# Hybrid decoder layer: transposes of the memory result and of attention results 0 to 6 by DMA in place of TensorE

## What was changed

`ymem` is stored to DRAM as it is, with the tokens on the rows; `ym5` is later filled from it by one DMA transpose of 1024 x 512 bf16. Each `yb` of the query tiles 0 to 6 is turned by one DMA transpose of 128 x 1024 bf16 from SBUF to SBUF, issued by SyncE ahead of the next `gt` load. The tile 7 stays with TensorE. The waits follow.

```diff
 # slots: no Y slot for g = 0 to 6 any more
-                if (i, cg, part) == (3, 0, 3):
-                    out.append(("Y", g))
...
-def ybank(g):
-    return (GI[("V", 2 * g + 3, 3, 0)] if g < NJ - 1 else GI[("W", 6, 1)]) + 1
+YBANK = GI[("W", 6, 1)] + 1
...
-    ymscr = nc.dram_tensor("ymscr", [128, 4, 1024], BF16, kind="Internal").ap()
+    ymscr = nc.dram_tensor("ymscr", [NJ, 128, 512], BF16, kind="Internal").ap()
...
 # first part, slots
-                if 1 <= i < 5:
-                    for j in (2 * i - 2, 2 * i - 1):
-                        put("ymt", None, j, 0)
 # p2_tensor
-                        if kind == "ymt":
-                            if t == 0:
-                                e.wait_ge(s_ym, 32)
-                            for hh in range(4):
-                                inst = e.transpose(out=pm_[:].bitcast(BF16)[:, hh * 128:(hh + 1) * 128], in_=ymem[:, t, hh * 128:(hh + 1) * 128], identity=ident[:])
-                        elif kind == "lm":
+                        if kind == "lm":
 # p2_scalar
                         if k == 12:
-                            e.wait_ge(d_yms, 16)
+                            e.wait_ge(s_mex, 16)
...
                         if ct == 0:
                             e.wait_ge(s_ym, 32)
+                            e.dma_start(out=ymscr.rearrange("j p c -> p j c"), in_=ymem[:]).then_inc(d_yms, 16)
...
-                            inst = e.copy(out=ymT[:, :, t * 128:(t + 1) * 128], in_=pm_[:].bitcast(BF16)[:, 0:512].rearrange("p (h t) -> p h t", t=128))
-                        if kind == "ymt" and t == NJ - 1:
-                            e.wait_ge(*ev_of[mi])
-                            e.dma_start(out=ymscr, in_=ymT[:]).then_inc(d_yms, 16)
 # p4_sync
+                def turn_y(g):
+                    e.wait_ge(s_y, 8 * g + 8)
+                    e.dma_start_transpose(out=qT[:, :, g * 128:(g + 1) * 128], in_=yb[:].rearrange("p h d -> p (h d)")).then_inc(d_yt, 16)
+
...
                         if g >= 1:
-                            e.wait_ge(s_y, 8 * g)
+                            turn_y(g - 1)
                         e.dma_start(out=gt[:], in_=gscr[g].rearrange("p (h d) -> p h d", d=128)).then_inc(d_gt, 16)
-                e.wait_ge(s_y, 8 * 7)
+                turn_y(NJ - 2)
                 e.dma_start(out=gt[:], in_=gscr[7].rearrange("p (h d) -> p h d", d=128)).then_inc(d_gt, 16)
...
                 e.dma_start(out=yc5[:], in_=ycscr).then_inc(d_y5, 16)
-                e.dma_start(out=ym5[:], in_=ymscr).then_inc(d_y5, 16)
+                e.wait_ge(d_yms, 16)
+                e.dma_start_transpose(out=ym5[:], in_=ymscr.rearrange("j p c -> (j p) c")).then_inc(d_y5, 16)
 # p4_gpsimd
-                e.wait_ge(s_omm, nacc("ymt"))
+                e.wait_ge(d_yms, 16)
                 e.memset(V[0][:], 1.0).then_inc(s_init, 1)
 # p4_tensor
-                                if (i, cg) == (3, 1) and n >= 3 and n % 2 == 1:
-                                    e.wait_ge(s_yev, (n - 3) // 2 + 1)
...
                                     e.wait_ge(d_y5, 32)
+                                    e.wait_ge(d_yt, 16 * (NJ - 1))
...
 # p4_vector, YD slot
                                 if g >= 1:
-                                    e.wait_ge(s_ytr, g)
+                                    e.wait_ge(d_yt, 16 * g)
```

More of the change, by code:

```diff
@@ L343, in build_nc @@
             mqT = at("mqT_1", [128, 4, 1024], BF16, A_WK + 20480)
-            ymT = at("ymT_1", [128, 4, 1024], BF16, A_WK + 20480)
             mkT = at("mkT_1", [128, 4, 256], BF16, A_P)
@@ L845, in p2_scalar @@
                             inst = e.activation(out=gfs[GB[gi]][:, t, :], in_=pm_[:, 0:GW], func=AF.Silu)
-                        elif kind == "mg":
+                        else:
                             inst = e.activation(out=gmem[:, t, gi * GW:(gi + 1) * GW], in_=pm_[:, 0:GW], func=AF.Silu)
-                        else:
-                            inst = e.copy(out=ymT[:, :, t * 128:(t + 1) * 128], in_=pm_[:].bitcast(BF16)[:, 0:512].rearrange("p (h t) -> p h t", t=128))
                         inst.then_inc(s_oevA, 1)
@@ L1053, in build_nc @@
             d_xo = [sem(f"d_xo{i}") for i in range(3)]
-            d_fg, d_y5 = sem("d_fg"), sem("d_y5")
+            d_fg, d_y5, d_yt = sem("d_fg"), sem("d_y5"), sem("d_yt")
             d_out = [sem("d_out0"), sem("d_out1")]
@@ L1265, in p4_tensor @@
                                 if (j, ncg) == (6, 2):
-                                    e.wait_ge(s_yev, NJ)
+                                    e.wait_ge(s_yev, 1)
                             if (j, ncg, part) == (0, 0, 4):
@@ L1275, in p4_tensor @@
                             g = slot[1]
-                            gi = ybank(g)
+                            gi = YBANK
                             e.wait_ge(s_ev, gi - 1)
@@ L1489, in p4_vector @@
                             g = slot[1]
-                            gi = ybank(g)
-                            e.wait_ge(s_ytr, g + 1)
+                            gi = YBANK
+                            e.wait_ge(s_ytr, 1)
                             e.tensor_copy(out=qT[:, :, g * 128:(g + 1) * 128],
```

## What the kernel has to compute

```python
# SEQ = 8192, D_MODEL = 2048, 8 FoX heads and 4 memory heads of 128, conv width 512
h = rmsnorm(x, norm_g[l])
proj = h @ w_in[l]
(cv_a, cv_b, cv_gate, fq, fk, fv, f_logit, fox_gate, mq, mem_gate) = jnp.split(proj, SPLITS, axis=-1)
...
y_conv = (u @ w_conv_pw[l]) * jax.nn.silu(cv_gate)
...
y_fox = fox_attention(fq.reshape(shp), fk.reshape(shp), fv.reshape(shp), logf)   # causal, 8192 keys
y_fox = y_fox * jax.nn.silu(fox_gate)
...
y_mem = memory_attention(mq.reshape(B, S, N_MEM_HEADS, HEAD_DIM), mk.reshape(mshp), mv.reshape(mshp))
y_mem = y_mem * jax.nn.silu(mem_gate)

y = jnp.concatenate([y_conv, y_fox, y_mem], axis=-1)
x = x + y @ w_out[l]
return rmsnorm(x, final_g)
```

## The kernel as it stood

| | |
|---|---|
| median of 3 runs | 1631.04 us (lowest 1628.93) |
| profiled execution: time / span of its slowest core | 1627.74 us / 1626.2 us |
| TensorE matmul busy | 1596.1 us, 98% of the span |
| TensorE weight load / VectorE / ScalarE / GpSimd busy | 59% / 46% / 56% / 8% |
| TensorE busy, 290 to 330 us (the memory result is transposed) | 38.47 of 40 us |
| TensorE busy, 1460 to 1500 us (end of step 15) | 40.00 of 40 us |
| DMA engines' busy share, 1460 to 1500 us | 0.90 |
| DMA engines' busy share, 1500 to 1626 us (step 16) | 0.39 |
| granted TensorE clock of the cores, as a share of 2.4 GHz | 0.995 to 0.999 |

### Profiler output for the unedited kernel

The page is one execution under the profiler, slowest core; times in us unless marked ns, Lnnn a source line. Parts: engine busy times, 40 slices in busy tenths (PEclk is TensorE's granted clock), DMA queues, the critical chain, the costliest instruction groups (busy, mean ns, idle before and its releaser), DMA issues.

```text
span 1626.2 us, 33070 instructions; the slowest of 8 cores (1615.0 to 1626.2 us)
## 1 busy us (share of the span) xinstructions
PE 1596.1 (98%) x10936; PEld 963.9 (59%) x10936; DVE 755.3 (46%) x1745; ACT 915.3 (56%) x1806; POOL 132.6 (8%) x270
## 2 busy tenths in 40 slices
PE   7999999999999999999999999999999999999997
PEld 4565884455656565656565656566565655665443
DVE  5389997622433443334343433443343444432344
ACT  6543343633868777777686868665564643422432
POOL 1001100030000000000000000000002025611000
PEclk8999999999999999999999999999999999999999
DMA  9999975675606060506060614335162451559442
GB/s 242 226 178 209 202 163 91 142 198 137 143 11 151 15 149 15 142 16 150 15 144 17 160 29 129 54 110 116 41 156 42 122 105 59 117 91 209 174 149 85
DMA packets 52007, 191.21 MB, mean 118 GB/s; under 512 B 8324, under 2 KB 13060, under 8 KB 44548
## 3 DMA queue, kind: packets, MB, share of 16 engines
q0 software_dynamic: 13792, 65.54, 25.5%
q1 hardware_dynamic: 33462, 118.83, 23.1%
q10 hardware_dynamic: 4592, 4.72, 0.9%
HBM read 242.02 MB, written 12.58 MB: 157 GB/s over the span
## 4 chain that ended last, share of the span: by engine, by line
PE 89%; DMA 6%; ACT 1%; issue 1%; DVE 1%; POOL 0%; SPq 0%; ACTq 0%; DVEq 0%; POOLq 0%
PE pm L1185 26%; PE pm L1199 25%; PE pmm L749 8%; PE pO L1252 8%; PE pS L1230 7%; PE pm L1270 7%; PE pmm L743 5%; DMA wv<-w_out 2%; DMA wb<-w_pack 2%; DMA xp<-w_in 1%; DMA xp<-x_all 1%; DMA xb<-x_own 1%; PE pmm L752 1%; PE pmm L734 0%; ACT xp L303 0%
## 5 line engine op out<-in xcount | busy, mean ns | idle before, releaser
L1185 PE MATMUL pm<-wv,xT 128*128 128x384 bf16 (+1 forms) x3072 | 514.6, 310 | 0.0
L1199 PE MATMUL pm<-xT,wk 128*128 128x512 bf16 x2048 | 504.7, 379 | 0.0
L1185 PEld LDWEIGHTS pm<-wv,xT 128*128 128x128 bf16 x3072 | 285.4, 98 | 117.1
L1340 ACT ACTIVATE P<-pS,bnd,rstd 128x384 bf16<-128x384 f32 (+3 forms) x376 | 223.6, 602 | 199.5 <-PE pS L1230 115.6
L1334 ACT ACTIVATE P<-pS,bdg,rstd 128x128 bf16<-128x128 f32 x392 | 178.9, 456 | 185.1 <-PE pS L1230 168.2
L1199 PEld LDWEIGHTS pm<-xT,wk 128*128 128x128 bf16 x2048 | 184.5, 98 | 149.2
L1252 PEld LDWEIGHTS pO<-V,P 128*128 128x128 bf16 x2192 | 178.3, 98 | 114.9 <-issue 6.0
L1252 PE MATMUL pO<-V,P 128*128 128x129 bf16 x2192 | 241.3, 221 | 1.0 <-DVE P L1446 0.8
L1337 ACT ACTIVATE P<-pS,bnd,rstd 128x384 bf16<-128x384 f32 (+2 forms) x392 | 239.0, 610 | 0.0
L1230 PE MATMUL pS<-qT,KT 128*128 128x384 bf16 (+3 forms) x712 | 235.1, 330 | 1.6 <-ACT P L1337 0.9
L1371 DVE CAST KT<-pm 128x512 bf16<-128x512 f32 x128 | 88.5, 691 | 236.5 <-PE pm L1199 236.4
(11 more groups left out here) (168 smaller groups left out, 1048.5 us busy)
## 6 DMA issues: line engine op xcount, KB each, us to landing
xp<-x_all SPq DMA_DIRECT2D x128, 512.0 KB, 4.8
xT<-x_t POOLq DMA_DIRECT2D x32, 1024.0 KB, 11.8
wb<-w_pack POOLq DMA_DIRECT2D x44, 512.0 KB, 15.7
xp<-w_in SPq DMA_DIRECT2D x32, 512.0 KB, 8.2
xb<-x_own SPq DMA_DIRECT2D x8, 1024.0 KB, 13.2
xo<-x_own SPq DMA_DIRECT2D x8, 1024.0 KB, 6.4
out<-obuf SPq DMA_DIRECT2D x15, 512.0 KB, 2.6
wv<-w_out POOLq DMA_DIRECT2D x8, 512.0 KB, 20.5
```

The costliest lines, as they stand in the source:

```text
L1185: inst = e.matmul(out=pm[gi % 2][:, 0:w], lhsT=x_[:, k, i * 128:(i + 1) * 128], rhs=wv[:, k, c0:c0 + w], start=(k == 0), stop=(k == 15))
L1199: inst = e.matmul(out=pm[gi % 2][:], lhsT=wk[:, k, h * 128:(h + 1) * 128], rhs=x_[:, k, :], start=(k == 0), stop=(k == 15))
L1340: inst = e.activation(out=P[t % NPB][:, 0:128 * w], in_=pS[t % 2][:, 0:128 * w], func=AF.Exp, bias=bnd[c % 2][:, kt, h:h + 1], scale=r_)
```

## Measured

New time over old: 1.0255, so slower.

| | before | changed |
|---|---|---|
| median | 1629.24 us | 1679.67 us |
| ratio to before, 95% interval | | 1.0255 (1.0209 to 1.0301) |
| profiled execution, span of the slowest core | 1626.2 us | 1678.6 us |
| spans of the other cores | 1615.0 to 1623.6 us | 1625.6 to 1655.7 us |
| TensorE matmul busy on the slowest core | 1596.1 us (98%) | 1596.7 us (95%) |

The change makes the kernel 2.1% to 3.0% slower. The ratio compares undisturbed executions alone (1656.87 to 1680.12 us for the changed kernel), leaving out those in which four of the cores ran slower at a lower granted clock, so it is lower than that of the two medians. TensorE's busy time is the same, so the added time is waiting, and it falls very unevenly on the cores.

A forecast was written before the change was run, and what follows sets the result against it. The prediction took TensorE to bound the kernel, with matmul 98% of the span. It summed 1631.0 - 8.6 us for removed transposes + 4 us for DMA waits to about 1626 us, range 1617 to 1650 us.

The forecast's parts named there:

- TensorE bounds the kernel, so what leaves it shortens the kernel, by 8 to 9 us: Nearly everywhere: 56 yb and 32 ymem transposes leave TensorE, 88 times 98 ns, 8.6 us; gain 8 to 9 us.
- The first six yb transposes are hidden: The first six 256 KB DMA transposes have most of a step, some 80 us, before their queue or result is needed.
- A transpose may take twice as long there and still be in time: ym5 at 1463 us: plain load landed after 18.7 us, output projection starts at about 1501 us, so doubling still fits.
- 4 us set for the busy stretch: From 1463 us, DMA engines 0.90 busy: TensorE idle time from the last yb and ym5 transposes, set at 4 us.
- The other way that the prediction named: Two transposes at 1463 us need about 90 us, not 37; projection some 50 us late, 1675 us; slower by over 2%: 0.13.
- Extra DMA work in that stretch shows directly as idle time: Before the output projection, w_out rows already came 0.8 us late, so added DMA work there idles TensorE; 4 us set.

## Review

### Why the prediction was wrong

**Main cause.** Predicted were 1626 us, measured 1679.67 us. The DMA transpose that fills ym5 (1 MB) runs while GpSimd's last eight w_out loads (4 MB) are on the same DMA engines, and there it lands after 39 to 82 us instead of the 11 to 20 us of the plain load of ym5 before. The projection on TensorE cannot start without it: on the slowest core TensorE waited 38.3 us for it, 11.9 us more for w_out rows that came late behind it, and sat idle for 7.9 us for which the profile shows no cause, 58.1 us against the 59.2 us that this core lost. With the transpose replaced by a plain load of the same bytes, which leaves the memory result unturned, and all other parts of the change in place, the kernel took 1629.17 us (ratio to before 0.9983). With the eight w_out loads held back until ym5 had landed, the transpose landed after 14.6 to 15.6 us on every core, and a second transpose of the same megabyte, put at about 420 us, far from these loads, landed after 6.1 to 7.3 us.

**TensorE bounds the kernel, so what leaves it shortens the kernel, by 8 to 9 us.** The mechanism is right where nothing later waits for DMA; the size was too high. The figure took 88 transposes at 98 ns, the time of a weight load. Step 9, for one, went from 70.64 to 70.19 us on core 5 when its eight transposes left, 0.056 us each, so 88 of them are about 4.9 us. On six cores TensorE came to the projection 2.6 to 5.4 us earlier than before, on core 5 7.4 us; some 2.4 us of the latter lie in step 13 alone (63.42 against 61.01 us), which is more than its eight transposes cost and was not traced further.

**The first six yb transposes are hidden.** Right. In the changed kernel the seven held SyncE for 1.2 to 1.6 us each and landed after 4.7 to 7.3 us. With only these six moved to DMA the kernel took 1628.14 us against 1631.47 us, ratio 0.9980 (0.9971 to 0.9990), a gain of 0.1 to 0.3% and the part of the change that pays.

**"A transpose may take twice as long there and still be in time", with 4 us set for the busy stretch.** This is the step that failed. The prediction doubled the 18.7 us landing of the plain ym5 load, found that it would still fit before the projection, and set 4 us for all waits there. Measured waits of TensorE for DMA at the projection's start were 6.1 to 50.2 us. The factor of the landing, core by core, was 2.0 to 7.1 (from 19.6 to 39.3 us on core 7, from 11.6 to 82.3 us on core 0). The plain load's landing did not show how a transfer of another kind would share the engines. The profile had shown the danger: a DMA share of 0.90, and w_out already 0.8 us late. The other way that the prediction named was that transposes run several times slower than copies, so that the projection starts some 50 us late and the kernel takes 1675 us; it was given 0.13. Its time came close, and the projection started 43 us late on core 0, but by another mechanism: the transpose was not slow by itself (6.1 to 7.3 us away from the w_out loads), only beside them, and the 1 MB transpose alone made the delay.

**How much is packet size, how much the transpose.** The 1 MB as plain loads in 4096 runs of 256 bytes, with the memory result left unturned, made TensorE wait 4.2 to 8.8 us and the kernel took 1631.92 us, against 1631.47 us before. So small packets beside the large w_out loads explain some 40 us from issue to the start of the projection and the loss of the gain, not the loss of 50 us. What the transpose adds is a state in which the DMA engines of the core that issued first in its pair counted as busy and moved 28 to 65 GB/s from 1464 to 1480 us, against 163 to 168 GB/s on such cores with plain small packets. Which core it was follows the order of issue: in all eight pairs of two traces (the changed kernel, and the same with the second transpose added) the transpose issued 6 to 8 us earlier took longer to land. Why the transpose does this was not found. No run tells a core's own w_out loads from those of its neighbour, since all cores were held back together, and none tells their amount from their being GpSimd's.

The Trainium skill, in "DMA: Bandwidth & Descriptors", section "Queues, rings and completion order", says that each DMA engine goes round the queues that have work and drains a whole packet of one before it switches. The longer landing in 256-byte runs (some 40 us against 14 to 20 us in large runs) agrees with that, as such a queue would get fewer bytes a turn; no run shows the turns themselves.

The Trainium skill, in "Advanced Engine Details and Errata", section "X-Bar Transpose (TRN2)", says that "TRN2 transpose DMAs are as fast as regular DMAs". Away from the w_out loads this case nearly agrees: 4.7 to 7.3 us for a 256 KB yb, where a plain 256 KB gate load took 3.2 to 6.0 us before. Beside the w_out loads the measurement differs, 39 to 82 us against 11 to 20 us, and there it decides.

**Extra DMA work in that stretch shows directly as idle time.** Right, and stronger than set. Even with ym5 loaded plainly TensorE waited 0.8 to 5.9 us for w_out at the projection, before 0 to 0.84 us. Most of it comes from the seventh yb transpose, issued some 9 us ahead of the w_out loads: with seven by DMA and ymem turned by TensorE the ratio to before was 1.0005 (0.9990 to 1.0020) and the wait 1.0 to 6.2 us; with the seventh back on TensorE too the ratio was 0.9980 (0.9971 to 0.9990) and the wait at most 1.35 us.

### What to carry to other kernels

A transfer moved to DMA is free only where its landing is free: find the stretch it falls in, and if the engines are near full and a wait there already ends on a DMA, leave it on the compute engine. Move the early ones and keep the last. Do not scale a plain load's landing for a transpose under load; measure the transpose next to the loads that it will meet.

### What was unexpected of the hardware

- One 1 MB DMA transpose landed after 6.1 to 7.3 us in a quiet stretch, after 15 us with the other loads of its queue but without the last eight w_out loads, and after 39 to 82 us beside 4 MB of w_out loads.
- Under that load the issuing engine was held for 37.3 to 60.7 us by one transpose instruction. Nothing else could be issued from it; the next loads of the queue went out at 1516 us on core 0, before at 1495 us on the same core. The same megabyte in plain 256-byte runs held it too, for up to 24.9 us by one of its four instructions.
- Three cores of the changed kernel, all among those that issued first, had TensorE idle for 0.5, 1.6 and 7.9 us with nothing in the profile that it waited for, while their DMA engines moved 40 to 58 GB/s; with the second transpose added two cores had 3.8 and 4.9 us of it. That TensorE's instructions themselves came late behind the transpose would explain it and is not shown.
- The granted clock fell to the 1.2 GHz level (0.50 on core 0 from 1505 to 1515 us) while TensorE waited, and the first four matmuls after a wait took 1.87 us in place of 1.03.
